# Attention in 64x64 tiles of the array, keys ordered by residue, values with a column of ones, and a shorter pipeline

**Trace summary.** The page is one execution under the profiler, slowest core; times in us unless marked ns, Lnnn a source line. Parts: engine busy times, 40 slices in busy tenths (PEclk is TensorE's granted clock), DMA queues, the critical chain, the costliest instruction groups (busy, mean ns, idle before and its releaser), DMA issues. The chain is left out here.

```text
span 685.2 us, 10781 instructions; the slowest of 8 cores (676.8 to 685.2 us)
## 1 busy us (share of the span) xinstructions
PE 631.0 (92%) x4003; PEld 536.9 (78%) x4003; DVE 468.0 (68%) x1047; ACT 326.5 (48%) x629; POOL 17.7 (3%) x25
## 2 busy tenths in 40 slices
PE   4999998998999999998998759879999999999993
PEld 4886887887887777887874348669999999999782
DVE  4899965968954888356853647659877786875313
ACT  5784312433344422323653773448665665664332
POOL 1000300000000000201000000000000000000000
PEclk9999999999999999999999769979999999999997
DMA  7863253512466232683834569346555565550001
GB/s 210 235 195 92 71 153 126 169 57 88 149 173 170 78 93 78 145 214 105 273 33 52 200 186 288 133 133 253 220 220 220 201 240 197 206 187 33 0 1 62
DMA packets 49656, 101.69 MB, mean 148 GB/s; under 512 B 16261, under 2 KB 22981, under 8 KB 46452
## 3 DMA queue, kind: packets, MB, share of 16 engines
q1 hardware_dynamic: 49604, 101.00, 47.7%
HBM read 92.03 MB, written 10.76 MB: 150 GB/s over the span
## 5 line engine op out<-in xcount | busy, mean ns | idle before, releaser
L92 PE MATMUL ffn_bank<-tail_x_hi,tail_up_hi 128*128 128x258 f32 x352 | 100.5, 286 | 1.4 <-PEq L63 1.4
L94 PE MATMUL ffn_bank<-tail_x_hi,tail_up_lo 128*128 128x258 f32 x352 | 100.3, 285 | 0.0
L93 PE MATMUL ffn_bank<-tail_x_lo,tail_up_hi 128*128 128x258 f32 x352 | 100.1, 284 | 0.0
L971 ACT CAST proj_x_hi<-proj_x_raw 128x512 fp32r<-128x512 f32 (+1 forms) x72 | 43.5, 605 | 105.3 <-DMA proj_x_raw<-in_x_by_residue 54.7
L1113 DVE TENSOR_TENSOR proj_x_lo<-proj_x_raw,proj_x_hi 128x512 fp32r<-128x512 f32 (+1 forms) x72 | 48.5, 674 | 58.5 <-ACT proj_x_hi L971 42.2
L92 PE MATMUL proj_bank<-proj_x_hi,proj_w_hi 128*128 128x512 f32 (+1 forms) x160 | 62.4, 390 | 8.8 <-DVE proj_x_lo L1113 8.8
L2100 DVE TENSOR_TENSOR tail_up_lo<-tail_up_lo_raw,tail_up_hi 128x2048 fp32r<-128x2048 f32 x22 | 50.4, 2290 | 28.6 <-ACT tail_up_hi L2096 28.6
L92 PEld LDWEIGHTS ffn_bank<-tail_x_hi,tail_up_hi 128*128 128x128 f32 x352 | 67.7, 192 | 2.5 <-issue 1.7
L93 PEld LDWEIGHTS ffn_bank<-tail_x_lo,tail_up_hi 128*128 128x128 f32 x352 | 68.0, 193 | 0.7
L94 PEld LDWEIGHTS ffn_bank<-tail_x_hi,tail_up_lo 128*128 128x128 f32 x352 | 67.5, 192 | 0.0
L94 PE MATMUL proj_bank<-proj_x_hi,proj_w_lo 128*128 128x512 f32 (+1 forms) x160 | 59.6, 372 | 0.0
(11 more groups left out here) (362 smaller groups left out, 1457.7 us busy)
## 6 DMA issues: line engine op xcount, KB each, us to landing
tail_up_lo_raw<-in_ffn_w_up SPq DMA_DIRECT2D x22, 1024.0 KB, 6.9
ffn_down_lo_raw<-in_ffn_w_down SPq DMA_DIRECT2D x22, 512.0 KB, 3.5
proj_x_raw<-in_x_by_residue SPq DMA_DIRECT2D x32, 256.0 KB, 2.8
proj_x_raw<-in_x_by_token SPq DMA_DIRECT2D x32, 256.0 KB, 3.1
proj_w_raw<-in_w_in SPq DMA_DIRECT2D x24, 256.0 KB, 3.8
value_rows<-proj_v_rows SPq DMA_DIRECT2D x16, 256.0 KB, 4.2
att_v_far<-value_rows SPq DMA_DIRECT2D x1, 4096.0 KB
whole_w_out<-in_w_out SPq DMA_DIRECT2D x8, 512.0 KB, 9.1
```

Of the source, the lines that this page charges most:

```text
L92: pe.matmul(out, left[0], right[0], start=first, stop=False)
L93: pe.matmul(out, left[0], right[1], start=False, stop=False)
L94: return pe.matmul(out, left[1], right[0], start=False, stop=last)
L971: nc.scalar.copy(x_hi[:, slot, 0:width], x_raw[:, slot, 0:width]).then_inc(x_hi_ready, 1)
```

**Timings so far.**

| | us |
|---|---|
| median of 3 timed runs | 686.71 |
| lowest and highest | 685.03, 687.32 |
| span of the profiled execution (slowest of 8 cores) | 685.2 |
| other cores of that execution | 676.8 to 683.2 |

**Computes.**

```python
def dilated_branch(q, k, v, rel_bias, window, dil):
    # positions regrouped by residue mod dil; keys of a query: t, t-dil, ..., t-window
    s = jnp.einsum('brcqhd,brckhd->brchqk', qb, kw).astype(jnp.float32) * (Dh ** -0.5)
    s = s + jnp.transpose(bias, (2, 0, 1))
    s = jnp.where(valid, s, NEG_INF)
    m = jnp.max(s, axis=-1, keepdims=True)
    e = jnp.exp(s - m)
    den = jnp.sum(e, axis=-1)
    o = jnp.einsum('brchqk,brckhd->brcqhd', e, vw.astype(jnp.float32))
    o = o / jnp.swapaxes(den, -1, -2)[..., None]
    ...

def dilated_attention(q, k, v, rel_bias):
    for window, dil in DILATED_BRANCHES:
        o, l = dilated_branch(q, k, v, rel_bias, window, dil)
    ...
    wts = jax.nn.softmax(jnp.stack(lses), axis=0)
    o = jnp.sum(wts[..., None] * jnp.stack(outs), axis=0)
```

**Modification.** Scores of two blocks of queries (or two residues) and both heads of a pair are now four products of 64 rows by 64 columns of the array, straight from the unspread queries; a step holds two units, and its two units fill two banks. Keys are projected from the same input as the values, by residue mod 16, so that near keys are 16 runs of 12 and middle keys 4 runs of 48; values, masks and biases are put in the same order. Values get a leading column of ones for each head, so that the value product gives the denominators, and ScalarE no longer sums exponentials. VectorE writes the biased scores where ScalarE then takes their exponential in place. Transposes run one step behind the scores, value products two. The four transposed pieces of a step are one copy, the results of two units one copy. The spreading of queries for the far branch moves from VectorE to ScalarE. Near and middle results go out in fewer, contiguous stores as their halves are done; the side weights are loaded after the near stores and split beside the middle steps, the other weights after the middle ones. The raw biases load late in the projection stage, and the middle values after masking.

```diff
+def by_residue(first, step):
+    if step == 16:
+        return first + 16 * np.arange(PER_RES)
+    m, r = np.arange(NEAR_KEYS * step // 16), np.arange(0, 16, step)
+    return (first + 16 * m[None, :] + r[:, None]).reshape(-1)
...
+            def store_norms(g):
+                sp.wait_ge(rstd_ready, VALUES + g + 1)
+                part = slice(g * TILES, (g + 1) * TILES)
+                sp.dma_start(norms.rearrange("(r m) -> m r", r=RESIDUES)[:, part], rstd[:, part], allow_slow_non_contiguous=True).then_inc(norms_stored[g], DMA)
...
-                if c == 46:
-                    sp.wait_ge(norms_stored, DMA)
+                if c in NORMS_AT:
+                    store_norms(NORMS_AT[c])
+                if c == 43:
                     load_scale_row(KEYS)
                     load_scale_row(KEYS + 1)
...
-                if c == 48:
-                    sp.wait_ge(parameters.tables_ready, 1)
+                if c == BESIDE + RAW_BIAS_AT:
+                    sp.wait_ge(entry_ready, Q // 2)
                     sp.wait_ge(bands_stored, NH * DMA)
                     sp.wait_ge(ahead.halo_cleared, 3)
                     ahead.load(sp)
...
-                if c == BESIDE + 29:
-                    ahead.load_mid_values(sp)
+            sp.wait_ge(ahead.masked, 1)
+            ahead.load_mid_values(sp)
...
+            for tile in (ahead.halo_near_raw, ahead.halo_mid_raw, ahead.halo_far_bias):
                 nc.gpsimd.memset(tile[:, :], 0.0).then_inc(ahead.halo_cleared, 1)
-            pool.wait_ge(y_ready, Q)
-            for tile in (ahead.q_near, ahead.q_mid):
-                nc.gpsimd.memset(tile[:, :, :, :], 0.0).then_inc(ahead.cleared, 1)
...
                 if g:
                     act.wait_ge(v_stored[t], g * DMA)
                 act.wait_ge(product_ready, ENDED[g] + t + 1)
-                nc.scalar.activation(v_rows[:, t], bank[t][:, :], ACT.Copy, scale=rstd[:, r:r + 1]).then_inc(v_copied, 1)
+                nc.scalar.activation(v_rows[:, t].rearrange("p (h c) -> p h c", c=VROW)[:, :, 1:], bank[t].rearrange("p (h c) -> p h c", c=HEAD),
+                                     ACT.Copy, scale=rstd[:, r:r + 1]).then_inc(v_copied, 1)
...
-                if QUERIES_AT <= s < QUERIES_AT + 2:
-                    if s == QUERIES_AT:
-                        dve.wait_ge(ahead.cleared, 2)
-                    ahead.spread_near(s - QUERIES_AT)
-                    ahead.spread_mid(s - QUERIES_AT)
+                if s == QUERIES_AT:
+                    dve.wait_ge(y_ready, Q)
+                    ahead.spread_mid()
+                if s == PLAIN_AT:
+                    dve.wait_ge(ahead.loaded, ahead.loads * DMA)
+                    ahead.order_plain()
                 if s == MASKS_AT:
-                    dve.wait_ge(ahead.mask_loaded, DMA)
-                    dve.wait_ge(ahead.loaded, ahead.loads * DMA)
-                    for i in range(2):
-                        ahead.add_mask(i, masks)
+                    dve.wait_ge(ahead.mask_loaded, 2 * DMA)
+                    ahead.add_mask(0, masks)
                 if s == MASKS_AT + 1:
+                    ahead.add_mask(1, masks)
+                if s == MASKS_AT + 2:
                     for i in range(2, ahead.MASKS):
                         ahead.add_mask(i, masks)
...
+        for b, tile in ((0, self.near_raw), (1, self.mid_raw)):
+            for half in range(2):
+                put(tile[half * QB:(half + 1) * QB], line(b)[:, :, 0:NEAR_KEYS].rearrange("h q j -> q h j"))
...
+    def near_rows(self, first, i):
+        per = 16 // 2
+        return self.values[first:first + NEAR_KEYS].rearrange("(m r) d -> r m d", r=16)[i * per:(i + 1) * per]
+    def mid_rows(self, first, i, r, n):
+        return self.values[first:first + 4 * NEAR_KEYS].rearrange("(m i r) d -> i m r d", i=4, r=4)[i, :, r:r + n]
...
     def load_mid_values(self, sp):
-        MID, HALF_KEYS = BRANCHES[1][1], NEAR_KEYS // 2
-        for i in range(2):
-            row = WINDOW - OWN - MID * P + i * MID * HALF_KEYS
-            sp.dma_start(self.v_mid[:, i], self.values[row:row + MID * HALF_KEYS].rearrange("(p r) d -> p r d", r=MID)).then_inc(self.mid_vals_loaded, DMA)
...
+        MID = BRANCHES[1][1]
+        for i in range(4):
+            part = slice(i % 2 * MID_M, (i % 2 + 1) * MID_M)
+            sp.dma_start(self.v_mid[part, i // 2], self.mid_rows(OWN_AT - MID * P, i, 0, MID)).then_inc(self.mid_vals_loaded, DMA)
...
+    def spread_mid(self):
+        self.nc.vector.tensor_copy(self.q_mid[:, :, :, :], self.queries[:, :, HALO:QUERIES].rearrange("d p (q r) -> d p r q", r=BRANCHES[1][1]))
+    def order_plain(self):
+        self.nc.vector.tensor_copy(self.near_bias.rearrange("p h (r m) -> p h r m", m=NEAR_M), self.near_raw.rearrange("p h (m r) -> p h r m", m=NEAR_M))
...
+        of_keys = masks[0:P, at:at + width]
+        if M is None:
+            out, biased = out[:, :], biased[:, :]
+        elif len(out.shape) == 3:
+            out, biased = out.rearrange("p h (r m) -> p h r m", m=M), biased.rearrange("p h (m r) -> p h r m", m=M)
+            of_keys = of_keys.rearrange("p (r m) -> p r m", m=M).unsqueeze(1).to_broadcast(list(out.shape))
+        else:
+            out, biased = out.rearrange("p (r m) -> p r m", m=M), biased.rearrange("p (m r) -> p r m", m=M)
+            of_keys = of_keys.rearrange("p (r m) -> p r m", m=M)
+        ins = self.nc.vector.tensor_tensor(out, biased, of_keys, ALU.add)
+        if i == self.MASKS - 1:
+            ins.then_inc(self.masked, 1)
...
+        def near_keys(p, first):
+            m = first // 16
+            return keys[:, p].rearrange("d (r m) -> d r m", m=PER_RES)[:, :, m:m + NEAR_M]
+        def mid_keys(p, r, first):
+            m = first // 16
+            return keys[:, p].rearrange("d (i r m) -> d i r m", r=MID, m=PER_RES)[:, :, r, m:m + MID_M]
+        def half(tile, e):
+            return tile[e * HEAD:(e + 1) * HEAD]
+        for two in range(BLOCKS // 2):
+            blocks = range(2 * two, 2 * two + 2)
             for p in range(PAIRS):
-                first = T - OWN - P + blk * QB
-                unit("pair", P, [q_near[:, p, blk]], [keys[:, p, first:first + NEAR_KEYS]], (near_masked[:, blk, p] if blk < 2 else near_bias[:, p]),
-                     [(HALF_KEYS, v_near[:, blk, i, p * P:(p + 1) * P]) for i in range(2)])
-        for r in range(MID):
+                add_step("pair", NEAR_AT + two * PAIRS + p, [
+                    ([(half(queries, e)[:, p, HALO + blk * QB:HALO + (blk + 1) * QB], half(near_keys(p, OWN_AT - P + blk * QB), e)) for blk in blocks],
+                     (ahead.near_bias if two else ahead.near_masked)[:, 2 * p + e],
+                     [(HALF_KEYS, [v_near[:, blk, i, (2 * p + e) * VROW:(2 * p + e + 1) * VROW] for blk in blocks]) for i in range(2)]) for e in range(2)])
+        for two in range(MID // 2):
+            residues = range(2 * two, 2 * two + 2)
             for p in range(PAIRS):
-                unit("pair", P, [q_mid[:, p, r]], [keys[:, p, T - OWN - MID * P + r::MID]], mid_bias[:, p],
-                     [(HALF_KEYS, v_mid[:, i, r, p * P:(p + 1) * P]) for i in range(2)])
...
+        def tiled(lefts, rights, bias, pieces):
+            return ([*zip(lefts, rights)], bias, [(count, [vals[:, p * PAIR_VALS:(p + 1) * PAIR_VALS] for p in range(PAIRS)]) for count, vals in pieces])
+        NEAR_STEPS, HALO_STEP = BLOCKS // 2 * PAIRS, len(steps)
+        add_step("tiled", HALO_AT, [tiled([q_halo[:, p, 0] for p in range(PAIRS)], [near_keys(p, OWN_AT - NEAR_KEYS) for p in range(PAIRS)],
+                                          ahead.halo_near_bias[:, :], [(HALF_KEYS, v_halo_near[:, i, :]) for i in range(2)])])
+        add_step("tiled", HALO_AT + 1, [tiled([q_halo[:, p, 1 + q] for p in range(PAIRS)],
+                                              [mid_keys(p, MID - HALO + q, OWN_AT - MID * NEAR_KEYS) for p in range(PAIRS)],
+                                              ahead.halo_mid_bias[:, :], [(HALF_KEYS, v_halo_mid[:, i, q, :]) for i in range(2)]) for q in range(HALO)])
+        OLDER = P - FAR_Q
+        add_step("tiled", HALO_AT + 1 + HALO, [tiled([q_halo[:, p, 1 + q] for p in range(PAIRS)],
+                                                     [keys[:, p, r * PER_RES:r * PER_RES + OLDER] for p in range(PAIRS)],
+                                                     ahead.halo_far_bias[:, :], [(OLDER, v_far[0:OLDER, r, :])]) for q, r in enumerate(range(FAR - HALO, FAR))])
+        FAR_STEP = len(steps)
+        for two in range(FAR // 2):
+            add_step("tiled", FAR_AT + 2 * two, [tiled([q_far[:, p, r] for p in range(PAIRS)], [keys[:, p, r * PER_RES:(r + 1) * PER_RES] for p in range(PAIRS)],
+                                                       ahead.far_bias[:, :], [(P, v_far[:, r, :])]) for r in range(2 * two, 2 * two + 2)])
+        N = len(steps)
+        UNITS = [0]
+        for kind, slot, units in steps:
```

(189 more changed lines are left out.)

307 lines of the change are left out of this document (135 added, 172 removed).

**Outcome.** The kernel now needs 6.7% more time.

The changed kernel takes 733.18 us (median of 4 runs) beside 685.87 us for the kernel before in the same runs; the ratio is 1.0675, with a 95% interval of 1.0608 to 1.0743. It is 47 us slower; 670 us was forecast.

A forecast was written before the change was run, and what follows sets the result against it. Attention steps were taken as bound by VectorE at about 1.5 us, TensorE needing about 1.3. Gains of 24.5 us less losses of 7.5 gave 17, so 686.7 becomes 670 us, range 660 to 680.

The forecast's parts named there:

- a later start of the stage: Ahead of attention: middle values load only after masking, with state stores behind them, so the stage starts 3 us later.
- the bias loads: Late in projection: 20 bias loads block the input loads, a loss of 1.5 us.
- The attention stage: Near, middle, halo and far together: 24.5 us gained, from steps of two units and a shorter stall for side weights.
- the splits: In attention: the weight splits now lie beside the middle steps, a loss of 3 us.
- Four 64x64 tiles: On TensorE in attention: expected to run beside one another, as four tiles of 32 columns already do.
- a step of two units: In near and middle: about 1.3 us on TensorE and 1.5 on VectorE, so 1.5 us a step.
- the strongest counter-case: Attention: tiles run one after another, 2.6 us a step on TensorE, kernel 690 us; chance of slower 0.05.
- VectorE's share: In an attention step: two passes of 0.36 us, what follows them and one double-width copy, about 1.5 us.
- Near: Near branch of attention: 12 us at 1.5 us a step instead of 15.5, a gain of 3.5.
- The wait for side weights: In halo and far: their load goes out after near, so 3 us of the 8.2 us stall remain, gain 5.
- halo and far: Last branch of attention: 11 steps of 1.8 us, 20 us instead of 28.4, of which 7 counted as gained.
- Middle with the weight splits: Middle branch of attention: 12 us instead of 21.7, gain 9, plus 3 us lost to the splits.

**Why the prediction was wrong.**

**The main cause of the 47 us.** 670 us was forecast and 733.18 measured, and 38 of the 47 us of the slowdown are the stores of the input norms. The change split one store of the input norms (128 runs of 64 bytes, one for each partition) into four in which neighbouring partitions write neighbouring words of 4 bytes. Behind each of them the input loads stalled: ScalarE waited 24.0, 15.8, 10.7 and 11.4 us for a tile, and the projection was 45.3 us late after the fourth. With these stores alone written in runs of 16 bytes the changed kernel took 695.05 us instead of 733.18; with them alone added to the kernel before, that took 742.34 us instead of 686.42. The cost needs both short runs and their neighbourhood. Four stores of 512 runs of 4 bytes that landed 64 bytes apart left the kernel before at 690.59 us beside 689.99, while stores of only 128 adjacent runs of 4 bytes took it to 739.84; and the runs of 16 bytes, which are adjacent too, left the casts only 5.6 us late after all four stores, instead of 45.3.

The Trainium skill (DMA: Bandwidth & Descriptors, Specifications) gives 512 bytes as the least size for full rate and says that below it a DMA engine reads, modifies and writes. No run here shows the reading and writing back as such, and the size alone does not decide the cost: runs of 4 bytes 64 bytes apart are as far below 512 bytes as adjacent ones, and cost nothing that could be measured.

**The step that failed.** The prediction's sum had two losses ahead of attention (a later start of the stage, and the bias loads) and left the norm stores out altogether, without a reason; they stood in the diff, with their flag for slow transfers that aren't contiguous. The sum lacked its largest term: 45.3 us of delay in the projection when the last of them was through, and 38 us of the kernel's time by the run that mended them alone.

**The bias loads: sized too small.** 1.5 us was allowed for 20 loads that block the input loads late in the projection. Measured: the casts fell back another 12.5 us there. The queue first waited 2.7 us for GpSimd to clear the halo biases and then issued loads for 11.7 us, and ScalarE waited 14.5 us. With the norm stores and the order of the state stores mended, issuing these loads four at a time over five tiles gained nothing that could be told (684.83 against 686.66 us), so the time of their issue is not the main part. What is stays open between their transfer and the wait ahead of them.

**The later start of the stage: right in kind, sized too small.** 3 us were allowed for the state stores going out behind the load of the middle values, which waits for masking. The gap between projection and first score grew from 2.2 to 12.5 us: the queue waited for the last mask, issued four loads and two stores, and then 9.2 us for the stores to land, ahead of the barrier. In the kernel whose norm stores were mended, putting the state stores first cut the gap from 15.7 to 3.7 us and the time from 695.05 to 686.66 us.

**The attention stage: right in its mechanism and its total, off in its terms.** A net gain of 21.5 us was forecast within the stage (24.5 less 3 for the splits), and 20.8 came: 74.1 us became 53.3. Four 64x64 tiles do run beside one another. Once the clock is up a step of two units takes 1.67 us, where 1.5 had been estimated:

```profile
400.95 0.56 PE L1639 MATMUL att_bank<-mixers_keys,mixers_queries 64*64 64x192 f32 x8
...
402.63 0.56 PE L1639 MATMUL att_bank<-mixers_keys,mixers_queries 64*64 64x192 f32 x8
```

Eight instructions of 192 columns for four products, the work of two units, take 0.56 us, where two instructions for the one product of a single unit took 0.49 us on adjacent keys and 0.85 on keys at a stride of four, so the strongest counter-case (tiles one after another, 2.6 us a step) did not happen. The Trainium skill (TensorEngine Tiling (Array Packing), Tiling Modes, Key Properties) says that different tiles can load weights and multiply in parallel. For the multiplying the trace agrees, with its 0.56 us. VectorE's share, a copy of 512 columns in 0.68 us and two passes of 0.36, was no dearer than estimated:

```profile
403.25 0.36 DVE L1703 CUSTOM_DVE_ANT_0 att_exps<-att_bank,mixers_near_bias 128x192 f32<-128x192 f32 x1 [0.43 <-PE att_bank L1639]
...
403.53 0.35 DVE L1703 CUSTOM_DVE_ANT_0 att_exps<-att_bank,mixers_near_bias 128x192 f32<-128x192 f32 x1
...
403.81 0.68 DVE L1713 COPY att_expsT<-att_bank 96x512 f32<-96x512 f32 x1
```

It was TensorE that set the pace, not VectorE as the estimate had it (1.3 us for TensorE and 1.5 for VectorE): TensorE was busy for all of the 7.30 us from 397.0 to 404.3. Per unit, 1.67 us a step is 0.84 us, beside 1.00 (near) and 1.35 (middle) in the kernel before. As near and middle units did the same work there but for the stride of the keys, an estimate from these figures puts 0.35 of the 0.51 us that a middle unit gained down to the order of the keys, and only 0.16 to the tiles and the shape of the steps.

Within the stage terms erred both ways and offset each other, so that the total came out so close is partly luck. Near came out at 16.5 us instead of 12: its first steps ran at 1.2 GHz (granted clock 0.50 from 388 to 397 us) behind the 12.5 us in which TensorE had been idle, and took 2.93 us each (in the kernel with both sets of stores mended TensorE had been idle for 3.7 us, and the first 6 us of the stage ran at 1.2 GHz as well):

```profile
391.07 0.92 PE L1639 MATMUL att_bank<-mixers_keys,mixers_queries 64*64 64x192 f32 x8
...
394.00 0.92 PE L1639 MATMUL att_bank<-mixers_keys,mixers_queries 64*64 64x192 f32 x8
```

The wait for side weights shrank from 8.2 us to 1.8, where 3 had been expected, and halo and far took 21.4 us where 24.6 had been allowed (of 36.6 us before, which stop at the start of the last copy; to its end they are 36.9). Middle with the weight splits took 15.5 us where 15 had been allowed.

With the norm stores mended and the state stores first, the kernel took 686.66 us beside 686.42 for the kernel before, and the attention gain was just spent: its first score still started 17.8 us later than in the kernel before, 13.5 of them behind late input tiles; at the bias loads alone its casts had stepped back by 13.3 us, the largest loss that is left.

**What to carry to other kernels.**

Read a change's small stores for how they land, not for how much they carry: transposing stores in which neighbouring partitions write neighbouring 4-byte words held up the input loads of this kernel by 10.7 to 24.0 us each time, and a layout that kept a partition's four words together, with the reader taking the stride, avoided nearly all of it. In the view of the DMA issues, look at the time to landing of a store that carries next to nothing: here it was 33.2 us for the first store and 16.4 to 16.7 for the others, where the mended ones had 16.1 and 3.7 to 8.9. When a stage ends in a barrier, look for what the issuing queue does last, since a store behind a wait can become everyone's wait, as the 9.2 us for the state stores' landing did here. A gain in a stage is worth only what reaches it: check what was moved ahead of it, load by load.

**What the runs showed of the hardware that was not expected.**

- Four stores of 128 adjacent runs of 4 bytes, 512 bytes each, cost a kernel of 690 us 50 us, four of 512 adjacent runs cost 56 us in another set of runs, and four of 512 runs 64 bytes apart nothing (1.0015, interval 0.9994 to 1.0036).
- The stall reaches transfers issued ahead of the store: the tile issued at 89.39 us, 2.2 us before the norm store, was cast at 116.86, and the next issue of a tile took 12.0 us (17.6 us for one with 128 adjacent runs) instead of some 3.5 in the kernel before.
- While the first stall lasted the DMA queues moved at most 20 GB/s in most steps of 0.75 us. ScalarE's wait is put down to the input tile; only the store's own time to landing points at the store: 33.2 us for the first and 16.4 to 16.7 for the others, where the version with runs 64 bytes apart had 13.0 and 4.1 to 5.4. Which parts of the memory system the runs collide in was not shown.
